# Second-layer expert weights: four neighbouring rows per partition, and a round number loaded only in its branch

## The diff under test

Before, row 128 f + p of w2 went to partition p as its chunk f, so that a piece brought each partition two runs of 4 KB, 512 KB apart. Now w2 is cut into two halves of 512 rows, and row 512 h + 4 p + k goes to partition p: a piece brings each partition two neighbouring rows, one run of 8 KB. The rows of the activations must follow, so `turn_act` takes every fourth column, from j on, where it took a block of 128. The second layer itself is unchanged. Besides, the number of the rounds before this expert is loaded only inside the branch that needs it.

```diff
@@ -466,8 +466,11 @@
 
         def load_rounds(eng, e):
 
-            return (eng.value_load(rounds[0:1, 0, bass.ds(e, 1)], min_val=0, max_val=(T - 1) // CAP),
-                    eng.value_load(rounds[0:1, 1, bass.ds(e, 1)], min_val=0, max_val=E * (T - 1) // CAP))
+            return eng.value_load(rounds[0:1, 0, bass.ds(e, 1)], min_val=0, max_val=(T - 1) // CAP)
+
+        def rounds_so_far(eng, e):
+
+            return eng.value_load(rounds[0:1, 1, bass.ds(e, 1)], min_val=0, max_val=E * (T - 1) // CAP)
 
         def bank_rows(eng, n, rows):
             eng.wait_ge(tr_done, n + 1)
@@ -1095,7 +1098,7 @@
             def turn_act(signal):
 
                 for j in range(4):
-                    last = tp(bank[3][:, P * j:P * (j + 1)], act_[:, P * j:P * (j + 1)], ident[:, :])
+                    last = tp(bank[3][:, P * j:P * (j + 1)], act_[:, j:512:4], ident[:, :])
                 last.then_inc(signal, 1)
 
             def output(e, i, b):
@@ -1134,8 +1137,9 @@
 
             def extra(e, first):
 
-                n, r0 = load_rounds(pe, e)
+                n = load_rounds(pe, e)
                 with pe.If(n > 0):
+                    r0 = rounds_so_far(pe, e)
                     with pe.Fori(0, n) as j:
                         r = pe.snap(r0 + j)
                         pe.wait_ge(xg_evac, e + 1)
@@ -1235,7 +1239,7 @@
                 dst = ring[:, SLOT[n], :]
                 sp.dma_start(dst.rearrange("p (k n) -> p k n", k=src.shape[1]), src).then_inc(w_here[SLOT[n]], 16)
             w1 = d["moe_w1"][0].rearrange("e (k p) n -> p e k n", p=P)
-            w2 = d["moe_w2"][0].rearrange("e (k p) n -> p e k n", p=P)
+            w2 = d["moe_w2"][0].rearrange("e (h p k) n -> p e h k n", p=P, k=4)
 
             def expert_in(e, ready):
                 for i in range(EPI):
@@ -1244,9 +1248,9 @@
                     if i < KC:
                         sp.dma_start(dst, w1[:, e, i, :]).then_inc(w_here[w_slot(i)], 16)
                     else:
-                        f = 2 * (i - KC)
+                        h, k = (i - KC) // 2, 2 * ((i - KC) % 2)
                         sp.dma_start(dst.rearrange("p (k n) -> p k n", k=2),
-                                     w2[:, e, f:f + 2, :]).then_inc(w_here[w_slot(i)], 16)
+                                     w2[:, e, h, k:k + 2, :]).then_inc(w_here[w_slot(i)], 16)
 
             def first_ready(i):
                 if w_slot(i) in MEM_SLOTS:
@@ -1852,8 +1856,9 @@
                 link(tt(act_, lin_, sig_, ALU.mult), last_sig)
 
             def extra(e, first):
-                n, r0 = load_rounds(dve, e)
+                n = load_rounds(dve, e)
                 with dve.If(n > 0):
+                    r0 = rounds_so_far(dve, e)
                     c0 = [0]
                     with dve.Fori(0, n) as j:
                         r = dve.snap(r0 + j)
@@ -2335,8 +2340,9 @@
 
 
             def extra(e, first):
-                n, r0 = load_rounds(act, e)
+                n = load_rounds(act, e)
                 with act.If(n > 0):
+                    r0 = rounds_so_far(act, e)
                     with act.Fori(0, n) as j:
                         r = act.snap(r0 + j)
                         act.wait_ge(ex_dve, r * XD + XDVE["gate"])
```

## The program it belongs to

```python
def moe(h, router_w, router_b, moe_w1, moe_b1, moe_w2, moe_b2):
    ...                                          # top 4 of 32, softmax over them -> combine
    for e in range(N_EXPERTS):
        hid = xt @ moe_w1[e] + moe_b1[e]         # w1: (1024, 2048)
        act = clamped_swiglu(hid[:, :D_FF], hid[:, D_FF:])
        out = out + combine[:, e:e + 1] * (act @ moe_w2[e] + moe_b2[e]).astype(jnp.float32)   # w2: (1024, 1024)
    return out.astype(h.dtype).reshape(bsz, t_len, d)
```

## The kernel as it stood

| | |
|---|---|
| time, median of 3 (lowest to highest) | 1845.02 us (1843.89 to 1846.18) |
| the profiled execution | 1848.92 us, span 1847.2 us |
| busy, share of the span: PE, DVE, ACT, POOL | 91%, 39%, 20%, 7% |
| PE, expert stage: L1091 first layer, L1107 second layer | 470.7 us, 250.1 us |
| moved by DMA | 501.81 MB, 384 pieces of 1024 KB of them expert weights |
| DMA packets: all, under 8 KB, under 2 KB | 146233, 113232, 72514 |
| from issue to landing, expert weights, median | 20.3 us |
| last 20 of the 40 slices of the span, GB/s | 397 413 418 417 418 418 417 418 417 420 416 419 417 419 417 418 417 418 417 222 |

### Its profile

One profiled execution on the slowest core, in us unless ns is written; L12 is line 12 of the kernel. 1 busy time (PEld: TensorE's weight loads), 2 busy tenths in 40 slices (PEclk: granted clock), 3 DMA queues, 4 the chain that ended last, 5 costly groups with the idle time before them and its releaser, 6 DMA issues.

```text
span 1847.2 us, 26912 instructions
## 1 busy us (share of the span) xinstructions
PE 1681.7 (91%) x9795; PEld 964.7 (52%) x9796; DVE 718.2 (39%) x1757; ACT 362.9 (20%) x990; POOL 122.8 (7%) x160
## 2 busy tenths in 40 slices
PE   5999998899989999887989999999998989898997
PEld 3766786678878577666333333333333333333333
DVE  2555587768643322433222232222322222222223
ACT  1332436445332101211010110101101010101012
POOL 2000121112221000040000000000000000000000
PEclk8997999999999999997999999999999999999999
DMA  7773556454333354583899999999999999999995
GB/s 169 150 123 62 63 107 98 63 87 126 95 116 116 104 182 135 167 300 127 343 397 413 418 417 418 418 417 418 417 420 416 419 417 419 417 418 417 418 417 222
DMA packets 146233, 501.81 MB, mean 272 GB/s; under 512 B 10657, under 2 KB 72514, under 8 KB 113232
## 3 DMA queue, kind: packets, MB, share of 16 engines
q1 hardware_dynamic: 138624, 483.03, 72.6%
q0 software_dynamic: 2704, 9.70, 1.8%
q10 hardware_dynamic: 4835, 8.13, 1.4%
HBM read 492.25 MB, written 9.43 MB: 272 GB/s over the span
## 4 chain that ended last, share of the span: by engine, by line
PE 64%; DMA 12%; DVE 9%; SPq 9%; ACT 3%; issue 3%; ACTq 0%; DVEq 0%
PE bank L1091 13%; PE bank L552 12%; DMA ring<-in_moe_w 11%; PE bank L1107 9%; PE bank L623 8%; SPq L1245 5%; SPq L1248 4%; PE bank L644 3%; PE bank L781 1%; PE bank L866 1%; PE bank L828 1%; PE bank L864 1%; PE bank L1132 1%; DVE arena L1852 1%; DVE arena L1848 1%
## 5 line engine op out<-in xcount | busy, mean ns | idle before, releaser
L1091 PE MATMUL bank<-ring,arena 128*64 128x512 f32 x2048 | 470.7, 599 | 10.6 <-DMA ring<-in_moe_w 8.6
L1091 PEld LDWEIGHTS bank<-ring,arena 128*64 128x64 f32 x2048 | 139.4, 137 | 282.0 <-issue 220.1
L1107 PE MATMUL bank<-ring,arena 128*64 128x512 f32 x1024 | 250.1, 645 | 24.3 <-ACT arena L2363 24.3
L1897 DVE TENSOR_TENSOR xT<-xT,bank 128x288 f32<-128x288 f32 x256 | 99.4, 448 | 294.4 <-PE bank L1133 294.4
L623 PE MATMUL bank<-hT,ring 128*128 128x288 f32 x640 | 173.3, 414 | 1.4 <-ACT arena L2106 1.4
L1107 PEld LDWEIGHTS bank<-ring,arena 128*64 128x64 f32 x1024 | 78.4, 147 | 175.5 <-issue 172.7
L552 PE MATMUL bank<-hT,ring 128*128 128x288 f32 x512 | 133.9, 420 | 7.1 <-DVE hT L1390 7.1
L1893 DVE SCALAR_TENSOR_TENSOR arena<-bank,arena 128x512 bf16<-128x512 f32 x32 | 24.0, 750 | 294.5 <-ACT arena L2349 294.5
L623 PEld LDWEIGHTS bank<-hT,ring 128*128 128x128 f32 x640 | 118.0, 195 | 28.2 <-issue 1.7
L2355 ACT ACTIVATE arena<-arena 128x512 f32<-128x512 f32 x32 | 20.2, 630 | 567.5 <-DVE arena L1848 567.5
L552 PEld LDWEIGHTS bank<-hT,ring 128*128 128x128 f32 x512 | 98.7, 196 | 41.1 <-DVE hT L1390 7.2
(11 more groups left out here) (360 smaller groups left out, 1858.5 us busy)
## 6 DMA issues: line engine op xcount, KB each, us to landing
ring<-in_moe_w SPq DMA_DIRECT2D x384, 1024.0 KB, 20.3
ring<-in_w_in SPq DMA_DIRECT2D x32, 1024.0 KB, 9.6
ring<-in_xa_kv SPq DMA_DIRECT2D x8, 1024.0 KB, 5.9
ring<-in_cache_mem_k SPq DMA_DIRECT2D x8, 1024.0 KB, 4.9
ring<-in_cache_mem_v SPq DMA_DIRECT2D x8, 1024.0 KB, 5.0
ring<-in_state_gdn POOLq DMA_DIRECT2D x8, 512.0 KB, 6.0
out_state_s<-ring POOLq DMA_DIRECT2D x8, 512.0 KB, 4.2
ring<-in_conf_pw SPq DMA_DIRECT2D x4, 1024.0 KB, 5.1
```

The costliest lines, as they stand in the source:

```text
L1091: last = mm(half_of(1 + q // 2, q % 2), x[:, k, :], ring[:, w_slot(k), 512 * q:512 * (q + 1)], start=False, stop=(k == KC - 1), skip_group ...
L1107: last = mm(half_of(b, n), act_T[:, f % 4, CAP * (f // 4):CAP * (f // 4 + 1)], ring[:, w_slot(KC + i), o:o + 512], start=(f == 0), stop=(f ...
L1897: tt(xT[:, c, :], xT[:, c, :], bank[SCATTER[c % 4]][:, 0:T], ALU.add).then_inc(scat_add, 1)
```

## A guess before measuring

The prediction took the expert weight stream to bound the kernel, with PE close behind. 8.8 us from faster second-layer pieces plus 1 to 2 us from one load fewer made about 10 us less: 1835 us, range 1831 to 1841 us.

## Measured

New time over old: 0.9937, so faster.

The changed kernel took 1836.57 us (median of 5, 1834.17 to 1838.74), where the kernel before took 1846.18 us beside it (median of 5, 1843.89 to 1855.88). The ratio is 0.9937, 95% interval 0.9918 to 0.9956: 0.4% to 0.8% faster. The profiled execution took 1838.1 us, its span is 1836.3 us.

The account below looks back on a forecast made before the run.

Parts of the forecast that it names:

- The stream of expert weights sets the end: Expert stage, about 870 us to the end: 12.58 MB per expert in 30.12 us set the pace; before 1000 us PE does.
- The slow 10 us of each period: Second-layer pieces move at 409 GB/s, the rest at 422; taken cause: 4 KB runs against 8 KB, not the compute.
- The size, 0.32 us for each of 27 periods, 8.8 us: Four second-layer pieces, 4.19 MB, take 9.94 instead of 10.26 us per expert, from 1000 us to the last landing near 1815.
- The register load, 1 to 2 us: First two expert boundaries, sequencer waits of 2.21 and 3.46 us: one load fewer may give 1 to 2 us in all.
- The strided turn of the activations is free: Turn of the activations on PE: reads the same number of elements, 0.66 us per expert, inside PE's slack.
- The rival: New pieces' 8 KB skips in memory cost another 3%, giving back 0.3 us per expert, near 1854 us; slower had chance 0.06.
- The sum: Whole kernel: stream saving of 8.8 us plus 1 to 2 us for the load, about 10 us less, 1835 us.

## Review

### Why the prediction was right

The main cause of the measured gain is the length of the contiguous runs in memory from which the second-layer pieces are read, 8 KB instead of 4 KB. With the new row order alone the kernel took 1839.74 us against 1848.0 us, ratio 0.9953 (0.9933 to 0.9973); with the register load moved alone, 1846.37 us, ratio 0.9998 (0.9985 to 1.0011). Not every step of the prediction held: its small term for the load isn't settled, and it took the strided turn of the activations to be free for TensorE, which it is not.

**The stream of expert weights sets the end: right.** The prediction took the stream to set the pace from 1000 us to the last landing. The chain that ended last in the changed kernel still comes to the last expert by a transfer (start us, us, what):

```profile
1775.77 28.35 DMA ring<-in_moe_w
1804.16 1.96 PE bank L1094 x8
```

Before, the same transfer landed at 1815.2 us (1788.50 + 26.70). From 1000 us on the stream is saturated, so each 0.3 us saved on an expert reaches the end, though for much of the stage no engine is seen to wait for data. That last point the prediction told too coarsely. TensorE at its own pace needs 28.21 or 29.91 us for an expert of the changed kernel, with few exceptions in turn, 29.06 us in the mean, and the stream 29.82 us (12.58 MB at 422 GB/s). TensorE begins with up to 12 pieces ahead of it and uses that lead up. Before, with 30.12 us of stream against 28.97 us of TensorE, the lead lasted until about 1376 us; now TensorE waits for data again only from about 1640 us on. The starts of three experts of the changed kernel, by the timeline (start us, us of the first matmuls), show both paces of TensorE, 28.21 and 29.90 us, and no wait:

```profile
1173.88 0.61 PE L1086 MATMUL bank<-arena 128*64 128x512 bf16 x4
1202.09 0.61 PE L1086 MATMUL bank<-arena 128*64 128x512 bf16 x4
1231.99 0.61 PE L1086 MATMUL bank<-arena 128*64 128x512 bf16 x4
```

**The slow 10 us of each period belong to the runs of 4 KB: right.** The prediction read 409 GB/s in windows in step with the second-layer pieces and 422 beside them, and took the runs as the cause because the slow window kept its rate whatever TensorE did. With the same rows on the same partitions but a piece made of two runs of 4 KB for each partition, the rate was 411 GB/s and the time 1849.82 us, that of before (ratio 1.0015, 0.9993 to 1.0037). With four runs of 2 KB it was 386 GB/s and 1863.75 us (ratio 1.0075, 1.0059 to 1.0092). The DMA engines were as busy in the slow windows as in the fast ones (share 1.01 to 1.03), so the queue that feeds them was not the limit. A piece of 1024 KB so takes 2.485 us at 422 GB/s with 128 runs, 2.564 us at 409 with 256, and 2.716 us at 386 with 512: 79 ns for the first 128 runs more, 152 ns for the next 256. The cost goes with the count of runs. Spread over 16 DMA engines, 8 and 16 runs more for each, that is about 10 ns a run (8 ns by the 411 GB/s).

The Trainium skill, DMA: Bandwidth & Descriptors, section "Why small descriptors are slow (HBM only)", names a fixed overhead of about 3 cycles for each packet, with 32 bytes of data moved in a cycle, and 32 bytes of metadata for each operation. In kind this case agrees: bytes equal, packets fewer, rate higher. As an estimate by that page, one packet of 8 KB in place of two of 4 KB saves 3 of 262 cycles, 1.1%, and 0.4% more for the metadata; the windows here show 422 against 409, 3.2%, and the measurement decides.

**The size, 0.32 us for each of 27 periods, 8.8 us: right within the error of the runs.** The product is 8.6 us, not 8.8. The new row order alone gave 8.7 us by its ratio (5.0 to 12.4 us by the interval), and its last expert started 8.6 us earlier than before (1790.19 against 1798.8 us). About 1 us of that 8.6 was there before the stream was saturated: the fifth expert started at 999.34 against 1000.31 us.

**The register load, 1 to 2 us: not settled, and partly put in the wrong place.** The prediction counted on the load of a round number that now stands inside its branch. It read the gain from the waits at the first two expert boundaries, 2.21 and 3.46 us. Of these only the second shrank, to 1.61 us in the changed kernel and 2.25 us with the load moved alone; the first stayed near 2.1 us (and was 1.73 us with both loads in place). The clearest saving is one that the prediction didn't count, before the first expert: 6.26 and 6.40 us of wait with two loads, 5.22 us with one in both kernels that differ from those in the load alone. From the third boundary on no such wait is seen, as forecast.

Little of this saving outlives TensorE's clock. With the load moved alone the fourth expert started 2.42 us earlier than before (969.77 against 972.19 us), and the fifth only 0.72 us (999.59 against 1000.31 us), because the second layer between them ran at the lower granted clock (0.83 in the mean from 991 to 1001 us, where it was 1.00 before). First before, then with the load moved alone:

```profile
993.40 7.09 PE L1107 MATMUL bank<-ring,arena 128*64 128x512 f32 x32 [0.77 <-ACT arena L2363]
...
990.98 8.78 PE L1110 MATMUL bank<-ring,arena 128*64 128x512 f32 x32 [0.77 <-ACT arena L2369]
```

The changed kernel lost its lead at the same place in the same way, 2.58 us to 0.80 us. The last expert of the trace with the load moved alone starts 0.87 us earlier, and its span is 1.7 us shorter. The repeated runs of that kernel, 2.8 us below to 2.0 us above the time of before, hide either.

**The strided turn of the activations is free: right for the end, wrong for the engine.** The prediction said that it reads as many elements as before. It takes longer all the same. First the timeline's summary of the turn in the kernel before, then in the changed one (duration ns min/median/max, first and last start us):

```profile
L1098 PEld LDWEIGHTS bank<-ident,arena x128: 137/140/143, 900.0 to 1820.4; 128*128 128x128 f32 x128
L1098 PE MATMUL bank<-ident,arena x128: 272/273/329, 900.0 to 1820.5; 128*128 128x128 f32 x128
```

```profile
L1101 PEld LDWEIGHTS bank<-ident,arena x128: 195/210/220, 899.3 to 1809.4; 128*128 128x128 f32 x128
L1101 PE MATMUL bank<-ident,arena x128: 283/284/386, 899.3 to 1809.5; 128*128 128x128 f32 x128
```

TensorE's own pace goes from 28.12 and 29.82 to 28.21 and 29.91 us for an expert; the kernel with the old turn and one load keeps 28.12 and 29.82. The 0.09 us fall into the 0.76 us by which the stream (29.82 us for an expert) is still slower than TensorE (29.06 us in the mean).

**The rival: it didn't come about.** The new pieces skip 8 KB after every 8 KB in memory, and the prediction gave this as the strongest way to a slower time, 1854 us. Three windows of 10 us that cover a whole period of the changed kernel show 424, 422 and 421 GB/s, so the gapless first-layer pieces and the second-layer pieces move alike.

**The sum.** About 10 us less was forecast, 1835 us; 9.6 us less by the medians and 1836.57 us were measured. By the ratio, 0.9937, it is 11.6 us, with an interval of 8.1 to 15.1 us. So the term of the stream is shown, while the 1 to 2 us of the load are smaller than what these runs tell apart. In the single traces the changed kernel's stream was 2.7 us ahead by 1000 us and gained 8.1 us after it.

### What to carry to other kernels

Where a stage is bound by a weight stream, cut its rate into windows in step with the period of the loop: two kinds of transfer of the same size can have two rates, and a mean hides it. An order of rows that a matmul's contraction leaves free can be changed if the other operand follows, and it can join two runs into one; here the other operand's stride cost TensorE 0.09 us for an expert. The worth of the change is the bytes over the one rate less the bytes over the other, times the periods in which the stream is saturated. Look also at what is left: here the stream needs 29.82 us for an expert and TensorE 29.06 us, so the next gain of this kind would end after 0.76 us for an expert.

### What the runs showed of the hardware

- A run cost 8 to 10 ns of its DMA engine, an estimate from the rates of pieces of 1024 KB: 422 GB/s with runs of 8 KB, 409 to 411 with 4 KB, 386 with 2 KB. In all these kernels a packet was as long as the run in memory, although the destination within a partition was gapless each time. Whether the cost arises at the read, at the write or between them isn't shown.
- A step of four f32 values, 16 bytes, in the operand that TensorE loads as weights took 210 ns for 128x128 where neighbouring values took 140 ns. The Trainium skill, SBUF — State Buffer, section "Door 1: The DMA port swizzle", says that SBUF is read in lines of 16 bytes and that an access that goes on to a new line pays a penalty; at this step every value lies in a line of its own, and the trace agrees. The same passage gives 4 fp32 values as how far one can stride for free; at a step of just 4 the load was not free, 210 against 140 ns, and the measurement decides.
- TensorE's granted clock fell in about every other expert for the second layer, with the same work and the same gaps ahead of it. Two windows of the changed kernel, 2 us into the second layer of neighbouring experts (window; its length; busy us of PE, PEld, DVE, ACT and POOL; PEclk, DMA share, GB/s). PEclk is 0.51 and 1.00, the levels of 1.2 and 2.4 GHz:

```profile
1604.00:1606.00 2.00, 2.00 (x8) 0.69 (x6) 0.00 (x0) 0.00 (x0) 0.00 (x0) 0.51 1.00 418
...
1634.00:1636.00 2.00, 2.00 (x12) 0.74 (x10) 0.00 (x0) 0.00 (x0) 0.00 (x0) 1.00 1.01 422
```

  The second layer took 8.78 us in the one and 7.09 us in the other, which is the whole difference between 29.91 and 28.21 us. TensorE was idle for 1.28 and 0.77 us ahead of both. Why only some are slowed isn't shown.
